# Half of the norms' products move from VectorE to GpSimd, and their conditioning scale moves into ScalarE's pass

**Profile.** How to read it: one execution, slowest core, us unless ns; L and a number is a source line. 1 busy time by engine, 2 the same in 40 slices (tenths; PEclk the granted TensorE clock), 3 DMA queues, 4 the chain that set the end, 5 groups by cost and what they waited for, 6 DMA issues and landing times.

```text
span 2715.1 us, 45640 instructions; the slowest of 8 cores (2709.1 to 2715.1 us)
## 1 busy us (share of the span) xinstructions
PE 2533.3 (93%) x16644; PEld 1484.3 (55%) x16644; DVE 1148.9 (42%) x2386; ACT 750.8 (28%) x1403; POOL 139.5 (5%) x267
## 2 busy tenths in 40 slices
PE   1678999999899999999999899999998999999997
PEld 0445555555565555655555555555556555555554
DVE  0554242333775523224268424223377552332427
ACT  2436101101541720110146610110154172011014
POOL 1000001000000000000000000100000000000000
PEclk9989999999999999999999899999999999999999
DMA  9663515425013233433511252442401221121203
GB/s 186 138 115 57 84 32 87 77 40 88 8 25 64 46 63 63 71 63 49 84 33 31 53 85 37 81 84 39 81 15 25 47 49 32 32 47 32 42 14 126
DMA packets 52996, 164.38 MB, mean 61 GB/s; under 512 B 4908, under 2 KB 14252, under 8 KB 52748
## 3 DMA queue, kind: packets, MB, share of 16 engines
q0 software_dynamic: 37872, 137.77, 30.7%
q1 hardware_dynamic: 14908, 23.68, 3.0%
HBM read 290.34 MB, written 10.68 MB: 111 GB/s over the span
## 4 chain that ended last, share of the span: by engine, by line
PE 86%; DMA 4%; DVE 4%; ACT 3%; issue 2%; DVEq 0%; ACTq 0%; POOL 0%; SPq 0%; POOLq 0%
PE ps L1017 22%; PE ps L1023 22%; PE ps L1035 21%; PE ps L1007 7%; PE ps L995 4%; PE ps L962 3%; DMA wsl<-t_ada 2%; PE ps L873 2%; DMA arena<-sp 1%; PE ps L861 1%; DVE wk L1355 1%; DVE tmp L1236 1%; PE ps L915 1%; ACT hT L1119 1%; DMA xT<-xt 1%
## 5 line engine op out<-in xcount | busy, mean ns | idle before, releaser
L1017 PE MATMUL ps<-hT,wsl 128*128 128x512 bf16 (+3 forms) x3520 | 702.7, 342 | 13.6 <-ACT hT L1119 13.0
L1023 PE MATMUL ps<-hT,wsl 128*128 128x512 bf16 (+3 forms) x3520 | 694.5, 341 | 0.0
L1396 DVE TENSOR_TENSOR wk<-ps,sq 128x512 bf16<-128x512 f32 (+3 forms) x440 | 258.8, 588 | 969.9 <-PE ps L1023 915.9
L1035 PE MATMUL ps<-wk,wsl 128*128 128x512 bf16 (+3 forms) x3520 | 636.4, 338 | 0.0
L1164 ACT ACTIVATE sq<-ps 128x512 bf16<-128x512 f32 (+3 forms) x440 | 226.4, 514 | 1421.1 <-PE ps L1017 1402.2
L1251 DVE SCALAR_TENSOR_TENSOR xT<-ps,mod,xT 128x512 f32<-128x512 f32 (+2 forms) x640 | 409.7, 641 | 301.4 <-PE ps L1035 225.3
L1017 PEld LDWEIGHTS ps<-hT,wsl 128*128 128x128 bf16 x3520 | 344.9, 99 | 292.2 <-issue 27.5
L1023 PEld LDWEIGHTS ps<-hT,wsl 128*128 128x128 bf16 x3520 | 347.8, 99 | 275.5 <-issue 5.8
L1035 PEld LDWEIGHTS ps<-wk,wsl 128*128 128x128 bf16 x3520 | 343.4, 98 | 267.4 <-issue 1.8
L1007 PE MATMUL ps<-wk,wsl 128*128 128x512 bf16 (+3 forms) x1280 | 250.8, 340 | 1.0 <-DVE wk L1297 1.0
L1092 ACT ACTIVATE sq<-xT 128x512 bf16<-128x512 f32 (+3 forms) x360 | 188.6, 537 | 221.8 <-PE ps L873 137.2
(11 more groups left out here) (77 smaller groups left out, 862.8 us busy)
## 6 DMA issues: line engine op xcount, KB each, us to landing
wsl<-t_ada POOLq DMA_DIRECT2D x96, 512.0 KB, 12.4
wsl<-t_gate POOLq DMA_DIRECT2D x44, 512.0 KB, 7.0
wsl<-t_up POOLq DMA_DIRECT2D x44, 512.0 KB, 9.4
wsl<-t_down POOLq DMA_DIRECT2D x44, 512.0 KB, 9.4
wsl<-t_out POOLq DMA_DIRECT2D x16, 512.0 KB, 10.5
xT<-xt SPq DMA_DIRECT2D x2, 2048.0 KB, 34.1
wsl<-t_v POOLq DMA_DIRECT2D x8, 512.0 KB, 10.8
wsl<-t_u POOLq DMA_DIRECT2D x8, 512.0 KB, 10.3
```

Of the source, the lines that this page charges most:

```text
L1017: ins = pe.matmul(ps[:, pg, 0:n], wcols(("gate", i, t))[:, k, fc * 128:(fc + 1) * 128], hT[:, k, span(b)], start=k == 0, stop=k == 7)
L1023: ins = pe.matmul(ps[:, pu, 0:n], wcols(("up", i, t))[:, k, fc * 128:(fc + 1) * 128], hT[:, k, span(b)], start=k == 0, stop=k == 7)
L1035: ins = pe.matmul(ps[:, p, 0:n], wrows(tile)[:, kk % 2, oc * 128:(oc + 1) * 128], wk[:, kk, span(b)], start=kk == 0, stop=kk == nk - 1)
L1396: dve.tensor_tensor(out=wk[:, wc, span(b)], in0=ps[:, banks.place.get(("up", i, t, fc, b), 0), 0:n], in1=sq[:, sq_ring.place.get(("silu", ...
```

**Timings so far.**

| | before |
|---|---|
| times of three runs, us | 2721.95, 2724.89, 2850.11 |
| median, us | 2724.89 |
| span of the profiled execution, slowest core, us | 2715.1 |
| spans of the 8 cores, us | 2709.1 to 2715.1 |
| TensorE matmul busy, us | 2533.3 (93%) |
| VectorE busy, us | 1148.9 (42%) |
| ScalarE busy, us | 750.8 (28%) |
| GpSimd busy, us | 139.5 (5%) |
| mean granted TensorE clock of the cores | 0.974 to 0.986 of full |

**Task.**

```python
def _rmsnorm(x, g):
    y = x * lax.rsqrt(jnp.mean(x * x, axis=-1, keepdims=True) + EPS)
    return y * g

for i in range(DEPTH):                      # DEPTH = 4
    sh1, sc1, g1, sh2, sc2, g2 = _adaln(c, w_ada[i], b_ada[i])
    h = _rmsnorm(x, norm_mix[i]) * (1 + sc1) + sh1
    x = x + g1 * mixer(i, h)
    h = _rmsnorm(x, norm_ffn[i]) * (1 + sc2) + sh2
    x = x + g2 * ((silu(h @ w_gate[i]) * (h @ w_up[i])) @ w_down[i])
return _rmsnorm(x, norm_final), ...
```

**Patch.** For chunks 0, 2, 4 and 6 the product is done by GpSimd, for chunks 1, 3, 5 and 7 by VectorE. Both now multiply x and the root alone, and ScalarE's pass takes the conditioning scale as its scale beside the shift. The new semaphore `tp_new` tells ScalarE of GpSimd's products; the 16 sample tokens stay on VectorE.

```diff
@@
+VEC = (1, 3, 5, 7)
+GP = tuple(c for c in range(8) if c not in VEC)
...
@@ all engines
+    def on_vector(c):
+        return c in VEC
+
+    def tmp_slot(w, i, wh, b, c):
+
+        last_h = i % 2 == 0 and wh == 0 and b == order[-1]
+        q = tmp_ring.take((i, wh, c, b), ((sg.h_new, ("last", i, c) if last_h else (i, wh, c, b)),))
+        for signal, event in tmp_ring.earlier[(i, wh, c, b)]:
+            w.wait_ge(*signal.at(*event))
+        return q
...
@@ scalar_program, norm_rstd
-            reader = (sg.y_new, (b, 7)) if key == "fin" else (sg.t_new, (*key, 7, b))
...
-            r = rstd_ring.take((key, b), (reader,))
-            for signal, event in rstd_ring.earlier[(key, b)]:
-                w.wait_ge(*signal.at(*event))
+            r = rstd_ring.take((key, b), ((key, b),))
+            for past, pb in rstd_ring.earlier[(key, b)]:
+                if past == "fin":
+                    w.wait_ge(*sg.y_new.at(pb, 7))
+                else:
+                    if VEC:
+                        w.wait_ge(*sg.t_new.at(*past, VEC[-1], pb))
+                    if blocks[pb].sample:
+                        w.wait_ge(*sg.t_new.at(*past, "s1"))
+                    w.wait_ge(*sg.tp_new.at(*past, GP[-1], pb))
...
@@ scalar_program, norm_shift
-            w.wait_ge(*sg.t_new.at(i, wh, c, b))
+            w.wait_ge(*(sg.t_new if on_vector(c) else sg.tp_new).at(i, wh, c, b))
             w.wait_ge(*sg.mod_new.at(i, 3 * wh))
+            w.wait_ge(*sg.amod_new.at(i, wh))
+            sc = Amod[:, i % 2, wh, c, 0:1]
             act.activation(out=hT[:, c, blk.p0:blk.p0 + blk.n_p], in_=tmp[:, q, blk.off:blk.n], func=AF.Identity,
-                           bias=sh, scale=1.0).then_inc(*sg.h_new.up(i, wh, c, b))
+                           bias=sh, scale=sc).then_inc(*sg.h_new.up(i, wh, c, b))
...
                 act.activation(out=hlast[:, c, :], in_=tmp[:, q, blk.n - 16:blk.n], func=AF.Identity,
-                               bias=sh, scale=1.0).then_inc(*sg.h_new.up("last", i, c))
+                               bias=sh, scale=sc).then_inc(*sg.h_new.up("last", i, c))
...
@@ vector_program, norm_scale
-            w.wait_ge(*sg.rstd_new.at((i, wh), b, 1))
-            w.wait_ge(*sg.amod_new.at(i, wh))
-            for past in x_written(x_of_norm((i, wh)), c, b):
-                w.wait_ge(*past)
+            q = tmp_slot(w, i, wh, b, c)
             if blk.sample and c == 0:
+                w.wait_ge(*sg.rstd_new.at((i, wh), b, 1))
+                w.wait_ge(*sg.amod_new.at(i, wh))
                 sample_norm(i, wh, b, r)
...
-            dve.scalar_tensor_tensor(out=tmp[:, q, blk.off:blk.n], in0=xT[:, c, blk.p0:blk.p0 + blk.n_p],
-                                     scalar=A[:, 0:1], in1=rstd[:, r, blk.off:blk.n], op0=ALU.mult,
-                                     op1=ALU.mult).then_inc(*sg.t_new.up(i, wh, c, b))
+            if on_vector(c):
+                w.wait_ge(*sg.rstd_new.at((i, wh), b, 1))
+                for past in x_written(x_of_norm((i, wh)), c, b):
+                    w.wait_ge(*past)
+                dve.tensor_tensor(out=tmp[:, q, blk.off:blk.n], in0=xT[:, c, blk.p0:blk.p0 + blk.n_p],
+                                  in1=rstd[:, r, blk.off:blk.n], op=ALU.mult).then_inc(*sg.t_new.up(i, wh, c, b))
...
@@ gpsimd_program
-        walk(Stages(load=load, load_pmat=load_pmat), cfg, plan)
+        def norm_scale(i, wh, b, c):
+            if on_vector(c):
+                return
+            blk = blocks[b]
+            r = rstd_ring.place.get(((i, wh), b), 0)
+            q = tmp_ring.place.get((i, wh, c, b), 0)
+            for signal, event in tmp_ring.earlier.get((i, wh, c, b), []):
+                w.wait_ge(*signal.at(*event))
+            w.wait_ge(*sg.rstd_new.at((i, wh), b, 1))
+            for past in x_written(x_of_norm((i, wh)), c, b):
+                w.wait_ge(*past)
+            pool.tensor_tensor(out=tmp[:, q, blk.off:blk.n], in0=xT[:, c, blk.p0:blk.p0 + blk.n_p],
+                               in1=rstd[:, r, blk.off:blk.n], op=ALU.mult).then_inc(*sg.tp_new.up(i, wh, c, b))
+
+        walk(Stages(load=load, load_pmat=load_pmat, norm_scale=norm_scale), cfg, plan)
```

More of the change, by code:

```diff
@@ L656, in __init__ @@
         self.t_new = new("t_new")
+        self.tp_new = new("tp_new")
         self.hs_new = new("hs_new")
@@ L677, in every @@
                  self.ones_new, self.mod_new, self.amod_new, self.x_new, self.gated,
-                 self.t_new, self.hs_new, self.zv_new, self.pl_new, self.ws_new,
+                 self.t_new, self.tp_new, self.hs_new, self.zv_new, self.pl_new, self.ws_new,
                  self.stat_new, self.vn_new, self.wk_new, self.prod, self.y_new]
@@ L1197, in ada_scale @@
                                      op1=ALU.mult).then_inc(*sg.amod_new.up(i, wh))
[L1199 to L1203, removed]
         def sample_norm(i, wh, b, r):
```

**Predicted.** The prediction took TensorE to bound the kernel. From 2724.9 us it took 6 us given back on waits, added 5 us of latency and 3 us for late loads: about 2727 us, range 2708 to 2756 us.

**Outcome.** New time over old: 1.0174, so slower.

The changed kernel takes 2771.57 us (median of 4 runs) against 2725.05 us for the kernel before beside it; the ratio is 1.0174, with a 95% interval of 1.0157 to 1.0191. It is slower by 1.7%, about 47 us (0.0174 x 2725).

What follows compares the result with a forecast made beforehand.

Steps and rivals of the forecast that it cites:

- TensorE bounds the kernel and relief of VectorE is worth little: Whole kernel: TensorE carries 86% of the chain of waits; VectorE, losing half of 199.0 us of products, seldom ends it.
- The loads stand behind products that wait for a root; about 3 us, in the first layer: GpSimd's queue, first layer: a few conditioning weight loads issued late behind the norm's products cost about 3 us.
- GpSimd's product, about 1.28 us as an estimate: Norm stages: each of GpSimd's 160 products takes twice VectorE's 638 ns, about 1.28 us, some 205 us in all.
- Plus 5 us for latency, minus 6 us given back: Norms: chunk 0 on slower GpSimd adds 5 us over 8 norms; TensorE's waits for hT and squares shrink by 6 us.
- ScalarE's pass keeps its 630 ns: Norm stages: ScalarE's pass stays at 630 ns with the conditioning scale, since it had a scale before.
- The strongest way to the other side: Norms: GpSimd's product over 2 us or VectorE slowed, loads slip every layer; 2790 us; slower by over 2%: chance 0.06.

**Why the prediction was wrong.**

The forecast was 2727 us, with a range of 2708 to 2756 us; the changed kernel took 2771.57 us, 1.7% more than before. It stayed within 2% of before, as the prediction held likely, but by a margin of 0.3% and not by the mechanism that the prediction had.

The main cause of the 1.7%: GpSimd's program both issues the weight loads and now waits for the norms, and one queue does these in order. Before, it ran ahead through the list of stages and issued each load as soon as its slot was free. With a product (or only a wait) for every second chunk in between, six loads of each layer could leave only after the last product of the norm ahead of the feed-forward part. In layer 1 they left within 3 us of each other (from 985.2 us), where before they had gone out from 879.6 to 933.7 us. TensorE, which needs them at once, waited 15.0 us more for gate and up tiles and 12.8 us more for conditioning tiles over the run, and was busy for 14 us longer with the same matmuls; the granted clock in that stage of layer 1 was 0.89, and 0.94 before. With those loads placed ahead of the products, and the products still on GpSimd, the ratio to before fell from 1.0174 to 1.0053, and TensorE was busy for 2532.4 us again (2547.6 us in the changed kernel, 2533.3 us before); with no product on GpSimd but its waits left in, it was 1.0136, and with those waits taken out as well 1.0006. So holding back the loads costs 33 to 35 us, measured both ways, with an uncertainty of about 7 us.

Point by point:

- **TensorE bounds the kernel and relief of VectorE is worth little.** Right as far as the runs go. VectorE was busy for 71 us less, and no kernel gained: even with the loads moved ahead, half of the products on GpSimd made the kernel 13 us slower than all of them on VectorE. No run shows the relief without the slower products.
- **The loads stand behind products that wait for a root; about 3 us, in the first layer.** The step that failed. The mechanism was named and its size was taken as a tenth of what it is, about 34 us: only the conditioning loads already seen as tight in the first layer were counted, and the one singled out there, issued at 161.97 us before and at 167.70 us after, still left when TensorE freed its slot. What was held back were six other loads in every layer. Loads with slack were taken as safe, and the question how much slack the new order takes away (82 us for the first of the six in layer 1) was not asked. The order of the walk, which puts the second gate and up tiles behind the whole pipeline, showed it.
- **GpSimd's product, about 1.28 us as an estimate.** A good size, 13% above the measured mean of 1.129 us; by shape the means are 1383, 1060 and 762 ns for 512, 384 and 256 columns. "GPSIMD Engine Reference" of the Trainium skill, section "4.1 Engine selection", has elementwise operations with two inputs about two times slower there than on VectorE. By that rule the trace agrees: VectorE took 684 ns for 512 columns with GpSimd idle, a ratio of 2.02.
- **Plus 5 us for latency, minus 6 us given back.** The latency for hT, counted as 5 us for chunk 0 in eight norms, and 6 us given back on the waits for squares and hT. The second is of the wrong sign. Neither wait shrank: TensorE's for squares went from 44.3 to 53.7 us, for hT from 13.0 to 16.1 us. ScalarE waits 45.3 us for GpSimd's products, and the squares of the next block stand in the same queue behind those passes. With the loads out of the way the products on GpSimd cost 13 us (1.0053 against 1.0006), where the two terms summed to a gain of 1 us. TensorE waited 53.7 and 52.4 us for squares in the two kernels with products on GpSimd, and 44.8 and 45.2 us in the two with all of them on VectorE, so the 8 to 9 us of added wait come with the products. That it works through ScalarE's queue is read from the waits; no run took it apart.
- **ScalarE's pass keeps its 630 ns.** Wrong: it took 722 ns in the changed kernel and 719 ns with all products on VectorE. The scale before was the constant 1.0; now it is a column with one number per partition. It costs no time, as the 1.0006 with only the scale moved shows. "ScalarE: Activation LUTs" of the Trainium skill, section "What ACT_TABLE_LOAD costs", states about 93 ns for each per-partition operand of a pass; the trace agrees, 89 to 92 ns more on the mean.
- **The strongest way to the other side: GpSimd so slow that eight chunks do not fit into a step, so that loads slip in every layer.** Half right. GpSimd's product took 1.129 us and not over 2 us. It did slow VectorE's (799 ns on the mean for 512 columns, 684 ns without products on GpSimd), and loads slipped in every layer, but not for lack of speed: holding them back cost as much when GpSimd computed nothing and only waited (35 us, against 33 us with its products).

**What to carry to other kernels.**

An engine that issues transfers is not free for other work because its busy share is 5%: the loads come early only because it can run ahead. Before giving it arithmetic or any wait, list the loads that stand behind the new instruction in program order, and move them ahead of it, or issue them from another queue (this second way was not tried). A load's slack is the time between its issue and its first use before the change, and one wait on the issuing engine can take all of it; here a slot stood free for about 82 us.

**What the runs showed of the hardware.**

- **VectorE and GpSimd stand in each other's way.** With all products on VectorE its product of 512 columns took 684 ns on the mean; in the changed kernel it took 799 ns. The mean hides two kinds: of the 64 products of this shape in the changed kernel 55 took 0.67 to 0.69 us, and nine, which began within 0.7 us after the start of a product on GpSimd, took 1.16 to 1.79 us. Where VectorE's began first, it was GpSimd's that took longer. Two pairs of rows of the kernel after show the two orders:

```profile
926.16 2.98 POOL L1458 TENSOR_TENSOR tmp<-xT,rstd 128x512 f32<-128x512 f32 x2 [7.62 <-ACT rstd L1127]
...
926.39 1.60 DVE L1251 TENSOR_TENSOR tmp<-xT,rstd 128x512 f32<-128x512 f32 x1
...
935.67 0.68 DVE L1251 TENSOR_TENSOR tmp<-xT,rstd 128x512 f32<-128x512 f32 x1
935.81 1.69 POOL L1458 TENSOR_TENSOR tmp<-xT,rstd 128x512 f32<-128x512 f32 x1 [4.75 <-DVE xT L1265]
```

In the first pair VectorE's product began 0.23 us after GpSimd's two and took 1.60 us. In the second it began 0.14 us before GpSimd's, which took 1.69 us, where one alone took 1.27 us. Small operations of VectorE suffer most: its product of x and the root for the 16 sample tokens (128 columns) took 290 ns before and 1064 ns after, on the mean of eight. "SBUF — State Buffer" of the Trainium skill, section "Who interferes with whom", says that a VectorE instruction with two inputs in on-chip memory contends with a GpSimd instruction that reads it. The trace agrees. VectorE's update of x, with one input in PSUM, kept its 750 ns for 512 columns in both kernels.

- **One more per-partition operand costs ScalarE a fixed time.** The small pass of 16 columns into `hlast` took 293 ns before and 389 ns after, 96 ns more; the pass of 512 columns took 717 and 808 ns, 91 ns more.

- **A burst of loads lands later on one core of each pair.** Before, the cores' spans lay within 6 us (2709.1 to 2715.1). In the changed kernel cores 0, 2, 5 and 6 took 2745 to 2754 us and their neighbours 1, 3, 4 and 7 took 2764 to 2771 us. In layer 1, where six loads leave together on every core, the up tile among them took 11.9 to 12.0 us from issue to landing on cores 0, 2, 5 and 6, and 15.5 to 17.0 us on cores 1, 3, 4 and 7. This is it on core 2 and on core 7:

```profile
977.79 11.99 DMA wsl<-t_up
...
986.84 17.04 DMA wsl<-t_up
```

With the waits alone, cores 1, 3, 5 and 7 took 2732 to 2736 us and cores 0, 2, 4 and 6 took 2751 to 2754 us; with the loads ahead the spans lay within 9 us again. Which core of a pair is the slow one changes from one run of a kernel to the next (in another run of the changed kernel it was 1, 2, 4 and 6); why was not tried.
